# A prologue in another order: positions in two parts, squares within the rounds, the last filter unit between block pairs

### What is the reference?

```python
h_lat = x + pos_embed_2d(n_lat, x.shape[-1], x.dtype)[None]
...
def hyena_filters(n, f_w1, f_b1, f_w2, f_b2, f_w3, f_b3, f_freq, log_decay):
    ...
    h = jnp.sin(f_freq[0].astype(f32) * (feats @ f_w1.astype(f32) + f_b1.astype(f32)))
    h = jnp.sin(f_freq[1].astype(f32) * (h @ f_w2.astype(f32) + f_b2.astype(f32)))
    h = (h @ f_w3.astype(f32) + f_b3.astype(f32)).reshape(n, HY_ORDER, 2, d)
    ...
    window = jnp.exp(-t_norm[None, None, :, None] * jnp.exp(log_decay.astype(f32))[:, :, None, :])
    h = h * window
    ...
    return k * lax.rsqrt(jnp.sum(k * k, axis=1, keepdims=True) + 1e-12)
...
h_lat = h_lat + 0.5 * m_lat[2] * swiglu(ada_pre(h_lat, norm_g[l, 0], m_lat[0], m_lat[1]),
                                        ffn_w_in[l, 0], ffn_w_out[l, 0])
```

### What was edited?

The results are the same. What moves:

- Positions come as a table of 272 columns (16 for the row part, 256 for the column part) instead of one value for each element, and are added in two instructions over four tiles each (`add_positions`), one in round 1 and one in round 2. Their load and that of the tokens stand ahead of `filter_unit(2)`, and `load_w(0)` ahead of `filter_unit(3)`.
- ACT makes decay and windows of unit 0 between the two sines. Windows (1,0), decay 2 with windows (2,0), and decay 3 with windows (3,0) stand ahead of the tap squares of the unit before. Token squares 0 and 1 stand ahead of decay 3, 2 and 3 among the spectra of unit 2.
- PE makes ada half 0 ahead of the first taps (with 5 instead of 8 keep-warms there) and half 1 behind them. In the rounds `sums` and `ada_turn` stand ahead of taps (u+1, 1). Token sums are made in two halves.
- Unit 3: taps (3,0) stand at the end of the prologue, taps (3,1) behind pair 0, sums and the first spectrum behind pair 1, the second spectrum behind pair 2. It has buffers of its own for windows.

```diff
-            filter_unit(2)
+            sp.dma_start(pos[:], dram["pos"]).then_inc(s_pos, 16)
             sp.dma_start(h[:], dram["tokens"]).then_inc(s_tok, 16)
-            sp.dma_start(pos[:], dram["pos"]).then_inc(s_pos, 16)
-            filter_unit(3)
+            filter_unit(2)
             load_w(0)
+            filter_unit(3)
             load_w(1)
...
             sine(0)
-            sine(1)
             decay(0)
             windows(0, 0)
             windows(0, 1)
+            sine(1)
             decay(1)
...
+            decay(2)
+            windows(2, 0)
+            tap_squares(1)
+            ada_copy(1)
+            spectrum_odd(1, 1)
+            windows(2, 1)
+            spectrum_odd(1, 0)
             token_squares(0)
             token_squares(1)
+            decay(3)
+            windows(3, 0)
+            tap_squares(2)
+            ada_copy(2)
             token_squares(2)
+            spectrum_odd(2, 1)
             token_squares(3)
+            spectrum_odd(2, 0)
             split_w(0)
+            windows(3, 1)
...
+            def add_positions(half):
+
+                x = h[:, 4 * half:4 * half + 4, LATC].rearrange("p k (r c) -> p k r c", c=64)
+                if half == 0:
+                    dve.wait_ge(s_tok, 16)
+                    dve.wait_ge(s_pos, 16)
+                    y = pos[:, 0:16].rearrange("p (k r a) -> p k r a", k=4, a=1)
+                else:
+                    y = pos[:, 16:272].rearrange("p (k a c) -> p k a c", k=4, a=1)
+                dve.tensor_tensor(x, x, y.to_broadcast([P, 4, 4, 64]), ALU.add).then_inc(h_ready, 4)
...
+            sum_diff(1)
+            ada_bias(0)
+            add_positions(0)
+            add_taps(1)
+            spectrum_out(1, 1)
+            taps(2, 0)
+            spectrum_out(1, 0)
+            taps(2, 1)
+            sum_diff(2)
+            ada_bias(1)
+            add_positions(1)
+            add_taps(2)
+            add_token_squares(1)
+            spectrum_out(2, 1)
             ada_bias(2)
+            add_token_squares(3)
             split_w(0)
+            spectrum_out(2, 0)
...
+            dve.wait_ge(u_ready, KT)
+            taps(3, 0)
+            def last_unit():
+
+                taps(3, 1)
+                sum_diff(3)
+                add_taps(3)
...
-            ffn(0, 0, ALLC, c0=0, n_ada=NFI, between=fold_filter_norm)
+            ffn(0, 0, ALLC, c0=0, n_ada=NFI, between=(last_unit, last_spectrum, fold_filter_norm))
...
                 in_pair(g0, cols, n)
+                p0 = 1
                 if f == 0:
+                    taps(3, 1)
+                    step(1)
                     pe.wait_ge(ada_mods, 4)
                     sums(3)
-                    pe.wait_ge(silu_done, 1)
                     spectrum(3, 1)
+                    step(2)
+                    pe.wait_ge(f_dve, DVE_F["im3"])
                     spectrum(3, 0)
-                with pe.Fori(0, NFI - 2) as i:
-                    step(1, i)
+                    p0 = 3
+                with pe.Fori(0, NFI - 1 - p0) as i:
+                    step(p0, i)
                 step(NFI - 1)
...
-            keep_warm(7, 8)
+            keep_warm(7, 5)
+            ada_half(0, 0)
             taps(0, 0)
             taps(0, 1)
+            ada_half(0, 1)
             for u in range(3):
-                taps(u + 1, 0)
+                if u < 2:
+                    taps(u + 1, 0)
                 spectrum(u, 1)
                 spectrum(u, 0)
-                taps(u + 1, 1)
                 if u < 2:
-                    ada_pair(u)
-                sums(u)
+                    sums(u)
                 ada_turn(u)
-                if u > 0:
-                    ada_pair(u + 1)
-            token_square_sums()
+                if u < 2:
+                    taps(u + 1, 1)
+                ada_pair(u + 1)
+            token_square_sums(0)
+            taps(3, 0)
+            pe.wait_ge(ada_mods, 3)
+            sums(2)
+            token_square_sums(1)
             ada_turn(3)
             pe.wait_ge(s_const, 32)
             rms_rows(0, ALLC)
-            keep_warm(7, 3)
+            keep_warm(3, 2)
```

More of the change, by code:

```diff
@@ L599, in _ @@
             windows(0, 1)
+            sine(1)
             decay(1)
[L601 to L613, removed]
+            windows(1, 0)
+            tap_squares(0)
+            ada_copy(0)
+            spectrum_odd(0, 1)
+            windows(1, 1)
+            spectrum_odd(0, 0)
+            decay(2)
[5 more added lines that the diff above has]
+            spectrum_odd(1, 0)
             token_squares(0)
             token_squares(1)
+            decay(3)
+            windows(3, 0)
+            tap_squares(2)
+            ada_copy(2)
             token_squares(2)
+            spectrum_odd(2, 1)
             token_squares(3)
+            spectrum_odd(2, 0)
             split_w(0)
+            windows(3, 1)
+            act.activation(col("warm"), col("one"), ACT.Sqrt)
             ada_copy(3)
@@ L1006, in ffn_in @@
                 step(0, 0, n_ada > 0)
-                if between:
-                    between()
+                p0 = 1
+                for stage in between:
+                    stage()
+                    if stage is not between[-1]:
+                        step(p0, 0, p0 < n_ada)
+                        p0 += 1
                 inner = min(n_ada, NFI - 1)
[L1010 to L1013, removed]
+                if inner > p0:
+                    with dve.Fori(0, inner - p0) as i:
+                        step(p0, i, True)
+                first = max(inner, p0)
                 if first < NFI - 1:
@@ L1621, in square_sums, with token_square_sums @@
                 mm.then_inc(ss_done, 1)
-            def token_square_sums():
-                pe.wait_ge(f_dve, DVE_F["hadd1"])
+            def token_square_sums(half):
+                pe.wait_ge(f_dve, DVE_F[f"hadd{half}"])
                 for t in range(4):
-                    for i in range(4):
-                        mm = pe.matmul(ss_col(0, t, 1), hsq[:, i // 2 * 2, i % 2, t * P:t * P + P], col("mean_w"),
-                                       start=i == 0, stop=i == 3)
-                mm.then_inc(ss_done, 1)
+                    for i in range(2):
+                        mm = pe.matmul(ss_col(0, t, 1), hsq[:, 2 * half, i, t * P:t * P + P], col("mean_w"),
+                                       start=half == 0 and t == 0 and i == 0, stop=half == 1 and i == 1,
+                                       skip_group_check=True)
+                if half == 1:
+                    mm.then_inc(ss_done, 1)
             def rms_rows(n, cols):
@@ L2103, in constants @@
     col_emb = np.concatenate([np.sin(ang_c), np.cos(ang_c)], axis=-1)
[L2104 to L2105 removed]
+    pos = np.concatenate([x.astype(f).T.reshape(4, P, -1).transpose(1, 0, 2).reshape(P, -1) for x in (row_emb, col_emb)],
+                         axis=1)
     j, s = np.arange(P)[:, None], np.arange(P)[None, :]
```

113 lines of the change are left out of this document (55 added, 58 removed), and 4 rows, old and new, of the table DVE_F.

### What did one profiled run look like?

The page is one execution under the profiler, slowest core; times in us unless marked ns, Lnnn a source line. Parts: engine busy times, 40 slices in busy tenths (PEclk is TensorE's granted clock), DMA queues, the critical chain, the costliest instruction groups (busy, mean ns, idle before and its releaser), DMA issues.

```text
span 1963.3 us, 25117 instructions
## 1 busy us (share of the span) xinstructions
PE 1939.4 (99%) x9626; PEld 1580.8 (81%) x9626; DVE 1214.9 (62%) x1623; ACT 659.0 (34%) x677; POOL 85.4 (4%) x169
## 2 busy tenths in 40 slices
PE   8999999999999999999999999999999999899998
PEld 3788888888876778888888788888887768599998
DVE  6877666558669867767654976323364447764445
ACT  4632222233321143121223422122243347544343
POOL 0010100000000000000000001000000010000000
PEclk9899999999999999999999999999999999999999
DMA  9355555423220125555543355323312223045553
GB/s 335 122 195 187 205 174 200 139 86 105 104 86 1 51 74 210 184 200 193 192 150 129 128 180 205 104 89 106 121 65 102 74 71 130 22 150 182 181 183 117
DMA packets 48323, 271.67 MB, mean 138 GB/s; under 512 B 5380, under 2 KB 6148, under 8 KB 24840
## 3 DMA queue, kind: packets, MB, share of 16 engines
q1 hardware_dynamic: 28536, 194.30, 28.1%
q0 software_dynamic: 19728, 76.55, 11.3%
HBM read 269.79 MB, written 1.05 MB: 138 GB/s over the span
## 4 chain that ended last, share of the span: by engine, by line
PE 94%; DVE 4%; ACT 2%; issue 1%; DMA 0%; DVEq 0%; SPq 0%; ACTq 0%
PE ps L1507 25%; PE ps L1508 25%; PE ps L1509 25%; PE ps L1889 2%; PE ps L1967 1%; PE ps L1534 1%; PE ps L1536 1%; PE ps L1539 1%; PE ps L1545 1%; PE ps L1500 1%; PE ps L1575 1%; PE ps L1570 1%; PE ps L1874 1%; PE ps L1929 1%; PE ps L2058 1%
## 5 line engine op out<-in xcount | busy, mean ns | idle before, releaser
L1507 PE MATMUL ps<-act_hi,w_hi 128*128 128x512 f32 (+1 forms) x2560 | 919.8, 359 | 3.3 <-ACT ht L787 1.0
L1508 PE MATMUL ps<-act_lo,w_hi 128*128 128x512 f32 (+1 forms) x2560 | 916.9, 358 | 0.0
L1509 PE MATMUL ps<-act_hi,w_lo 128*128 128x512 f32 (+1 forms) x2560 | 916.8, 358 | 0.0
L853 DVE TENSOR_TENSOR w_lo<-w_raw,w_hi 128x2048 fp32r<-128x2048 f32 x167 | 382.5, 2290 | 469.4 <-ACT w_hi L432 469.4
L1507 PEld LDWEIGHTS ps<-act_hi,w_hi 128*128 128x128 f32 x2560 | 484.4, 189 | 78.7 <-issue 5.6
L1508 PEld LDWEIGHTS ps<-act_lo,w_hi 128*128 128x128 f32 x2560 | 484.5, 189 | 70.6 <-issue 0.5
L1509 PEld LDWEIGHTS ps<-act_hi,w_lo 128*128 128x128 f32 x2560 | 484.4, 189 | 70.3
L432 ACT ACTIVATE w_hi<-w_raw 128x2048 fp32r<-128x2048 f32 x172 | 329.1, 1914 | 614.2 <-PE ps L1509 592.1
L884 DVE SCALAR_TENSOR_TENSOR ada_w<-ada_w,cond_bc 128x1024 f32<-128x1024 f32 x128 | 156.1, 1219 | 0.0
L884 DVE SCALAR_TENSOR_TENSOR ada_prod<-ada_w,cond_bc 128x1024 f32<-128x1024 f32 x128 | 156.0, 1219 | 0.0
L489 ACT ACTIVATE silu_g<-ps 128x1024 f32<-128x1024 f32 (+1 forms) x44 | 40.4, 919 | 295.1 <-PE ps L1509 295.1
(11 more groups left out here) (235 smaller groups left out, 1349.2 us busy)
## 6 DMA issues: line engine op xcount, KB each, us to landing
w_raw<-w_stream_dram SPq DMA_DIRECT2D x172, 1024.0 KB, 4.8
ada_w<-ada_rows_dram POOLq DMA_DIRECT2D x128, 512.0 KB, 3.7
ada_raw<-ada_stream_dram POOLq DMA_DIRECT2D x4, 1024.0 KB, 12.6
ada_in<-ada_stream_dram POOLq DMA_DIRECT2D x4, 1024.0 KB, 16.5
bd<-bd_dram SPq DMA_DIRECT2D x4, 768.0 KB, 6.3
edecay<-log_decay_dram SPq DMA_DIRECT2D x4, 512.0 KB, 9.5
h<-tokens_dram SPq DMA_DIRECT2D x1, 2048.0 KB, 12.7
wg<-wg_dram SPq DMA_DIRECT2D x3, 512.0 KB, 8.9
```

Source lines behind the costliest of these rows:

```text
L853: dve.tensor_tensor(w_lo[:, g % 2, :], w_raw[:, g % 2, :], w_hi[:, g % 2, :].bitcast(F32), ALU.subtract).then_inc(w_lo_done, 1)
L1507: pe.matmul(out, wh, xh, start=start, stop=False)
L1508: pe.matmul(out, wh, xl, start=False, stop=False)
L1509: return pe.matmul(out, wl, xh, start=False, stop=stop)
```

### What were the times without the change?

| what | before |
|---|---|
| median of 3 runs | 1963.38 us (1962.67 to 1964.55) |
| profiled execution | 1964.98 us |
| its span in the trace | 1963.3 us |
| PE busy | 1939.4 us (99%) |
| DVE busy | 1214.9 us (62%) |
| ACT busy | 659.0 us (34%) |
| chain that ended last, by engine | PE 94%, DVE 4%, ACT 2% |

### What happened to the run time?

Change in run time: +0.19%.

| | before | changed |
|---|---|---|
| median of 12 runs each | 1964.77 us (1962.67 to 1966.16) | 1968.63 us (1963.43 to 1970.73) |
| ratio to before, 95% interval | | 1.0019 (1.0012 to 1.0027) |
| profiled execution | 1964.98 us | 1967.02 us, span 1965.4 |

The kernel is slower by about 3.7 us. That lies at the bound of 0.2% that was set for "slower", and the forecast of 1968.2 is 0.4 from the median.

What follows compares the result with a forecast made beforehand. TensorE was taken to bound the loop of block pairs, so the time follows the first large matmul's start plus what goes between pairs: 1964.98 + 2.8 + 2.0 = 1969.8, median 1.6 below, 1968.2 us; range 1959 to 1972.5.

Steps and rivals of the forecast that it cites:

- the late load: SP's queue: tokens and positions now ahead of unit 2's weights and decay rows, which land at 39.5 instead of 30.0.
- Round 0: First taps in the prologue: about 1 us gained from the sines, some 3 us because the clock does not fall at 22.
- Unit 2's landing: SP's queue, interleaved with 3.68 MB of POOL's packets: unit 2 lands at 39.5 us, bounds 34.9 and 44.1.
- The path behind it: After unit 2's landing: ScalarE's decay, windows and squares end at 43.8, VectorE's additions at 45.7; TensorE's sums (1) wait until then.
- The half clock behind the wait: TensorE's sums, turn and taps behind the wait run at half clock, end at 53.3; unit 2's spectrum starts at 57.1.
- The tail: Prologue from unit 2's spectrum to the first large matmul: 21 us instead of 24.1, 16 at full clock throughout.
- The base: Start of the first large matmul in the kernel before, taken as 75.3; forecast 78.1, 2.8 us later.
- Between the block pairs: Taps (3,1) moved between blocks, where TensorE is the bound: 1.8 us, some 0.1 per further break, 2.0 in all.
- Sum: Whole kernel: profiled 1964.98 + 2.8 + 2.0 = 1969.8, the median 1.6 below that, so 1968.2 us.
- Loads in time: Rival, chance 0.15: unit 2 lands at 35 or before, large matmuls start at 66 to 70, time 1958.
- Late but full clock: Rival, chance 0.28: unit 2 lands at 37 to 40, matmuls after the wait at 2.4 GHz, time 1963.
- the test in the prediction: Profile signs: unit 2's decay near 39.5, sums (1) near 46 at clock 0.50, first large matmul near 78, taps about 1.8.

Runs made afterwards that it cites:

- the second profile: The unedited kernel before, run again for another profile: profiled execution 1962.85 us, first large matmul at 70.46 us, ratio 1.0002 (11 runs).
- holding POOL's part: Changed kernel with POOL's sixth ada part, and those behind it, asked for only when unit 2 has landed: 1963.15 us, ratio 0.9995 to the kernel before.
- the two series: Changed kernel without further edits, run beside the kernel before: medians 1968.63 us (12 runs) and 1967.59 us (11 runs).
- both edits: Changed kernel with POOL's sixth ada part held until unit 2 landed and unit 1's squares ahead of unit 2's decay: 1961.72 us, ratio 0.9984.

### Why was the prediction right, and where it was not?

The time is right (1968.2 against 1968.63) and so is the cause, the late load; but two terms were off, one each way, and that they cancel is luck.

- **Round 0, right.** The clock does not fall at 22: 1.00 in 10 to 30 three times, against 0.83, 0.91 and 0.83. The forecast's 3 us were taken from an execution in which it fell from 22 to 28, and with the 1 us from the sines they were too much: TensorE was through with the round at 34.1, 33.9 and 32.5 instead of 36.2, 34.5 and 35.6, 1.9 us earlier in the mean. The wait for unit 2 swallows that.
- **Unit 2's landing, right.** Forecast 39.5, measured 40.4 to 40.9. POOL's packets in between were 3.53 MB (forecast 3.68), and from the identity's landing to unit 2's it took 18.0 to 18.2 us (forecast 17.8). Most of the missing microsecond lies ahead of that: the identity landed at 22.2 to 22.7, not 21.7. The Trainium skill's 358 GB/s (DMA: Bandwidth & Descriptors, Specifications) had given 42; the measured 378 GB/s lies between it and the row of 415, nearer to the page.
- **The path behind it, right as far as it goes.** Squares end at 44.7 (43.8), additions at 46.7 (45.7), sums at 46.75, 47.12 and 46.64 ("near 46"). What it left out: TensorE needs unit 2's weights for taps (2,0), ahead of all this, and waits 2.7, 3.3 and 4.4 us for them.
- **The half clock behind the wait, wrong in place.** This is the step that failed: "sums 2.1, turn 1.84, taps 3.62 end at 53.3". With the wait for the weights left out, I put the fall behind the wait for the squares. It came ahead of it, in 36 to 43, where it costs little: in the first profile TensorE was through with the spectrum at 45.6 and still waited 1.12 us for the additions. In two of three profiles sums, turn and taps ran at full clock, in the third the taps alone took 3.74. The spectrum of unit 2 began at 53.85, 54.32 and 55.53 (mean 54.6), not at 57.1.
- **The tail, right.** Forecast 21, measured 20.0, 20.2 and 20.3 from that spectrum to the first large matmul, which therefore came at 74.7 in the mean instead of 78.1: 2.5 us of the difference from the step above, 0.8 from this.
- **The base, wrong.** The sum set 78.1 against 75.3. That 75.3 was the latest of three executions; their mean is 73.2. So by the means the prologue lost 1.5 us, not 2.8. Taking the profile's own time (1964.98) and then the distance to the median (1.6) corrects the total, but not the place: the second profile had 4.9 us less of prologue and 2.9 more behind it.
- **Between the block pairs, right in kind.** 1.5 us against 2.0. VectorE's extra work is hidden. The 0.1 us for each further break stood on no row, and the measured 1.5 leaves no room for it beside the taps' 1.8.
- **Sum.** Forecast + 4.8 on a median of 1963.4; measured + 3.7 to 3.9 on 1964.8, the median of before having risen by 1.4 with more runs. The two offsets cancel; the hit is closer than the argument deserved.
- **Rivals.** "Loads in time" is what holding POOL's part makes of the change: with the landing at 35.0 the first large matmul comes at 69.4, within the 66 to 70 that it gave, though the time was 1963, not 1958. Part of that is the base again (from 73.2 the gain is 3.8 us, not 7); and the clock is still 0.76 in 50 to 70. "Late but full clock" had the spectrum at 52 to 54 and the first large matmul at 72 to 75; in two of the three executions that is what came, or within 0.4 us of it. So the mechanism lies between this rival and the forecast, and its time of 1963 missed by the base: from 73.2 the same prologue is a loss. The granted clock of the runs bears on it too: of the changed kernel's 23 in the two series, the three at 0.994 took 1963.4 to 1964.6 us, the other twenty, at 0.990 to 0.993, took 1965.8 to 1970.7; the runs of the kernel before are at 0.992 to 0.994. Where the clock stays up, the changed kernel takes about as long as the kernel before; none of those three was profiled. The Trainium skill's 2.66 us for a table load (ScalarE: Activation LUTs, "What ACT_TABLE_LOAD costs") would have held sine 1; the loads took 1.28 here too, with the next instruction right behind them, and the first taps began at 16.98.

Of the test in the prediction, the decay near 39.5 (40.50, after an idle of 12.71 us), the sums near 46 and the taps of 1.88 us between blocks were seen; the granted clock of 0.50 at the sums and the first large matmul near 78 were not.

### What carries over to other kernels?

When a transfer moves ahead of another in one queue, price both: with the loads swapped back the wait only changed its name, and what helped was to take bytes out of the other queue, whose next parts nobody needed yet (with both edits TensorE waited 0.5 us for one of them). Ask of each load who needs its first byte, on every engine: the weights landed ahead of the decay rows, but TensorE wanted them earlier still. And before a difference of 0.2% is argued from one profile, profile the kernel before twice more: its prologue alone varied by 5 us.

### What was not expected of the hardware?

- The same program's prologue ended at 70.46, 73.91 and 75.31 us, with the granted clock at half in other places of it each time.
- The clock falls for a moment in one execution and not in the next, far behind the prologue and in code that every version shares: at 440 and 603 us in one profile of the kernel before, at 1638 in one of the changed kernel and near 728 in its other two.
- The clock also falls while TensorE is busy without a gap: at 30 us in two of three profiles of the changed kernel, and at 65 in all three, with 20.00 of the 20 us from 50 to 70 busy.
- Keep-warm matmuls moved the half clock to behind them, in the wait of round 1 as in the tail; in neither place did they shorten the time by more than the measurement can tell.
